# A gated-attention projection: three sparse weight tiles joined into one, and the steps that run beside it moved in the order

**Profiler page.** The page is one execution under the profiler, slowest core; times in us unless marked ns, Lnnn a source line. Parts: engine busy times, 40 slices in busy tenths (PEclk is TensorE's granted clock), DMA queues, the critical chain, the costliest instruction groups (busy, mean ns, idle before and its releaser), DMA issues. The chain is left out here.

```text
span 1798.3 us, 26476 instructions
## 1 busy us (share of the span) xinstructions
PE 1698.9 (94%) x10222; PEld 1448.4 (81%) x10222; DVE 1345.1 (75%) x2521; ACT 847.9 (47%) x1476; POOL 55.4 (3%) x113
## 2 busy tenths in 40 slices
PE   4899999898999999999999998999998999999997
PEld 3788877676888888877788766988897988989997
DVE  6678884876999999968984678699965555765594
ACT  2623335635544443245553565333344467665541
POOL 0910000000000000000000000000000000000000
PEclk9999999999999999999999999999999999999998
DMA  8343441031222226733553333554555454344452
GB/s 318 119 152 125 127 132 51 29 112 70 94 94 94 94 94 220 236 129 129 174 167 119 117 100 113 182 158 152 153 188 178 147 172 151 129 127 134 140 166 81
DMA packets 70150, 245.90 MB, mean 137 GB/s; under 512 B 7951, under 2 KB 9480, under 8 KB 69768
## 3 DMA queue, kind: packets, MB, share of 16 engines
q1 hardware_dynamic: 68024, 241.52, 41.5%
q10 hardware_dynamic: 2000, 2.69, 0.5%
HBM read 242.80 MB, written 1.11 MB: 136 GB/s over the span
## 5 line engine op out<-in xcount | busy, mean ns | idle before, releaser
L462 PE MATMUL banks<-m,weights_high 128*128 128x256 f32 (+1 forms) x4336 | 1045.0, 334 | 31.3 <-DVE weights_low L498 24.7
L462 PEld LDWEIGHTS banks<-m,weights_high 128*128 128x128 f32 x4336 | 737.2, 192 | 124.9 <-issue 23.3
L462 PE MATMUL banks<-m,weights_low 128*128 128x256 f32 (+1 forms) x2168 | 716.8, 331 | 0.0
L498 DVE TENSOR_TENSOR weights_low<-weight_ring,weights_high 128x1024 fp32r<-128x1024 f32 x293 | 355.5, 1222 | 226.8 <-ACT weights_high L493 225.9
L462 PEld LDWEIGHTS banks<-m,weights_low 128*128 128x128 f32 x2168 | 415.4, 192 | 37.5
L493 ACT ACTIVATE weights_high<-weight_ring 128x1024 fp32r<-128x1024 f32 x293 | 309.0, 1057 | 233.2 <-PE banks L462 152.9
L630 DVE SCALAR_TENSOR_TENSOR m<-m,columns 128x189 f32<-128x189 f32 (+4 forms) x856 | 321.8, 450 | 24.9 <-ACT m L570 24.7
L769 DVE SCALAR_TENSOR_TENSOR m<-weight_ring,m 128x1024 bf16<-128x1024 f32 x184 | 225.1, 1223 | 18.0 <-DMA weight_ring<-in_weights 12.2
L569 ACT ACTIVATE m<-banks,columns 128x512 f32<-128x512 f32 (+1 forms) x120 | 83.2, 693 | 303.8 <-PE banks L462 303.7
L462 PE MATMUL banks<-m,weight_ring 128*128 128x256 f32 x704 | 152.1, 379 | 0.0
L462 PEld LDWEIGHTS banks<-m,weight_ring 128*128 128x128 f32 x704 | 133.7, 190 | 18.1
(11 more groups left out here) (395 smaller groups left out, 1580.2 us busy)
## 6 DMA issues: line engine op xcount, KB each, us to landing
weight_ring<-in_weights SPq DMA_DIRECT2D x433, 512.0 KB, 3.7
m<-entering SPq DMA_DIRECT2D x32, 256.0 KB, 3.3
x<-in_tokens SPq DMA_DIRECT2D x1, 2048.0 KB, 14.3
m<-in_cmp_w SPq DMA_DIRECT2D x1, 2048.0 KB, 7.4
m<-in_cond SPq DMA_DIRECT2D x2, 512.0 KB, 4.9
out<-x ACTq DMA_DIRECT2D x8, 128.0 KB, 1.9
columns<-in_columns SPq DMA_DIRECT2D x1, 633.0 KB
m<-in_rg_w ACTq DMA_DIRECT2D x1, 512.0 KB, 3.5
```

Of the source, the lines that this page charges most:

```text
L462: mm = pe.matmul(out, lhsT, rhs, start=p.start and i == 0, stop=p.stop and i == len(passes) - 1)
L498: dve.tensor_tensor(w_lo[:, g % PARTS, :], K.ring[:, PLACE[PRODUCT_BLOCKS[g]] % RING, :], w_hi[:, g % PARTS, :].bitcast(F32), ALU.subtract ...
```

**Timings so far.**

| what | value |
|---|---|
| time, median of 3 runs | 1797.47 us (1797.27 to 1798.88) |
| profiled execution | 1799.98 us, span 1798.3 us |
| TensorE busy | 1698.9 us, 94% of the span |
| VectorE busy | 1345.1 us, 75% |
| ScalarE busy | 847.9 us, 47% |
| one product of a modulation block on VectorE (L769) | x184, 1223 ns mean |
| one low part of a weight block on VectorE (L498) | x293, 1222 ns mean |
| one high part on ScalarE (L493) | x293, 1057 ns mean |

**Reference program.**

```python
def even_features(h, w_in, a1, a2, ab, conv_w, conv_b, gate_b):
    gq, gk, gv, gg, mq, mk, mv, mo, mg = _split(h @ w_in, EVEN_SIZES)
    log_a = [(log_sigmoid((h @ a1[d]) @ a2[d] + ab[d]) / GLA_TAU) for d in range(2)]
    qk = silu(dwconv1d(concatenate([mq, mk], axis=-1), conv_w, conv_b))
    gates = (mg + gate_b).reshape(bsz, t, 4, ML_HEADS)
    ...
    li_f, lf_f = gates[:, :, 0], log_sigmoid(gates[:, :, 1])
    li_b, lf_b = gates[:, :, 2], log_sigmoid(gates[:, :, 3])
def gla_scan(q, k, v, log_a, s0):           # per chunk, each direction
    cum = cumsum(log_a); c_end = cum[:, -1]
    s_new = exp(c_end) * s + einsum(k * exp(c_end - cum), v)
    att = einsum(q, k, exp(cum[t] - cum[s]))   # s <= t
    o = att @ v + (q * exp(cum)) @ s
```

**Change tried.** The narrow weights share one tile now, so the projection has 29 items and 58 ticks. ScalarE takes three tensors out of that one bank: `low`, `li` (with the bias) and `lf` (without it; its bias is added later by one more operation on 36 rows). Steps up to the sums (tick 41) keep their ticks; keys, states, outputs and the end move to earlier ticks and closer together. The gate evictions wait for the half of the keys that reads the buffer they overwrite, no longer for both halves. The 28 modulation blocks of this stage are spread among 26 weight blocks, no longer among 28: two of the 26 are preceded by two modulation blocks.

```diff
-    ("mod0", 48 * KD), ("mod1", 48 * KD), ("even_in", 31 * KD), ...
+    ("mod0", 48 * KD), ("mod1", 48 * KD), ("even_in", 29 * KD), ...
...
-    one(biased(f["low"], 49, "low_one"))
+    def first_rows(act, bank):
+        for name, m in (("low", LOW_ROWS), ("li", MlstmGates.R)):
+            act.activation(f[name][0:m, :], bank[0:m, :], ACT.Identity, bias=K.col("first_b", rows=slice(0, m)), scale=1.0)
+        return act.activation(f["lf"][0:MlstmGates.R, :], bank[64:64 + MlstmGates.R, :], ACT.Copy)
+
+    one(first_rows)
...
-    one(biased(f["li"], 36, "ml_li_b"))
-    one(biased(f["lf"], 36, "ml_lf_b"))
...
-        one(put(f["gg"][:, j, :], ACT.Copy, after=gla.keys_ended))
+        one(put(f["gg"][:, j, :], ACT.Copy, after=lambda j=j: gla.keys_ended(j)))
...
+LOW_AT, LOW_ONE = MH, MH + 16
+LOW_ROWS = 32 + LOW_ONE + 1
...
     DECAYS, DIAGONAL, LEVELS, SPACING = 6, 11, 13, 4
-    SUMS, KEYS, STATES, OUTPUTS, END = 41, (44, 46), (48, 50, 52), (54, 56), 61
+    SUMS, KEYS, STATES, OUTPUTS, END = 41, (42, 45), (47, 48, 50), (51, 53), 57
...
-    def keys_ended(self):
-        return self.keyed.at(2)
+    def keys_ended(self, row):
+        return self.keyed.at(1 + row // 2)
...
-                r = slice(32 * d, 32 * d + 17)
+                r = slice(32 * d, 32 * d + LOW_ONE + 1)
...
-                act.wait_ge(*self.emptied(26))
+                act.wait_ge(*self.emptied(24))
...
     def logarithms(self, act):
         link, e = Link(act, self.step_a), self.e
+        link(act.activation(self.lf, self.lf, ACT.Identity, bias=self.K.col("ml_lf_b", rows=slice(0, self.R)), scale=1.0))
...
-    small = np.zeros((D, 3, P), f32)
-    small[:, 0, 0:16], small[:, 0, 32:48] = v["gla_a1"][0, 0], v["gla_a1"][0, 1]
-    small[:, 1, 0:4], small[:, 1, 32:36] = mg[:, 0:4], mg[:, 8:12]
-    small[:, 2, 0:4], small[:, 2, 32:36] = mg[:, 4:8], mg[:, 12:16]
+    small = np.zeros((D, P), f32)
+    for d in range(2):
+        small[:, 32 * d:32 * d + MH] = mg[:, 8 * d:8 * d + 4]
+        small[:, 32 * d + LOW_AT:32 * d + LOW_ONE] = v["gla_a1"][0, d]
+        small[:, 64 + 32 * d:64 + 32 * d + MH] = mg[:, 8 * d + 4:8 * d + 8]
```

More of the change, by code:

```diff
@@ L63 @@
 SEGMENTS = [
-    ("mod0", 48 * KD), ("mod1", 48 * KD), ("even_in", 31 * KD), ("even_out", 8 * 8), ("up0", 2 * KF * KD),
+    ("mod0", 48 * KD), ("mod1", 48 * KD), ("even_in", 29 * KD), ("even_out", 8 * 8), ("up0", 2 * KF * KD),
     ("down0", 8 * KF), ("ssd_in", 41 * KD), ("ssd_out", 8 * KI), ("up1", 2 * KF * KD), ("down1", 8 * KF),
@@ L124 @@
     ("mod_b0", 48), ("mod_b1", 48), ("mix_g0", 8), ("mix_g1", 8), ("ffn_g0", 8), ("ffn_g1", 8), ("final_g", 8),
-    ("conv_w0", 9 * 44), ("conv_w1", 9 * 44), ("conv_b0", 44), ("conv_b1", 44), ("low_one", 1),
-    ("ml_conv_w", 24), ("ml_conv_b", 8), ("gla_norm", 4), ("ml_norm", 4), ("ml_li_b", 1), ("ml_lf_b", 1),
+    ("conv_w0", 9 * 44), ("conv_w1", 9 * 44), ("conv_b0", 44), ("conv_b1", 44), ("first_b", 1),
+    ("ml_conv_w", 24), ("ml_conv_b", 8), ("gla_norm", 4), ("ml_norm", 4), ("ml_lf_b", 1),
     ("ssd_conv_w", 72), ("ssd_conv_b", 24), ("ssd_d", 16), ("ssd_norm", 16), ("ssd_dt_b", 1), ("ssd_a_log", 1),
@@ L1156, in _ @@
             sync.dma_start(K.cols[:], K.dram["columns"]).then_inc(*loads.up(16))
-            sync.dma_start(a2[0:49, :], K.dram["gla_a2"]).then_inc(*loads.up(16))
+            sync.dma_start(a2[0:LOW_ROWS, :], K.dram["gla_a2"]).then_inc(*loads.up(16))
             load_weights(K, sync, 0)
@@ L1284, in put @@
         return empty
-    def biased(dest, m, bias):
-        return lambda act, bank: act.activation(dest[0:m, :], bank[0:m, :], ACT.Identity,
-                                                bias=K.col(bias, rows=slice(0, m)), scale=1.0)
     def tokens(empty):
@@ L3439, in lay_out @@
     gq, gk, gv, gg, mq, mk, mv, mo, mg = np.split(w, np.cumsum([256, 256, 512, 512, 512, 512, 512, 512]), axis=1)
-    small = np.zeros((D, 3, P), f32)
-    small[:, 0, 0:16], small[:, 0, 32:48] = v["gla_a1"][0, 0], v["gla_a1"][0, 1]
-    small[:, 1, 0:4], small[:, 1, 32:36] = mg[:, 0:4], mg[:, 8:12]
-    small[:, 2, 0:4], small[:, 2, 32:36] = mg[:, 4:8], mg[:, 12:16]
-    parts["even_in"] = [feature_tiles(small[:, 0]), feature_tiles(gq), feature_tiles(gk), token_tiles(gv),
-                        feature_tiles(small[:, 1]), feature_tiles(small[:, 2]), feature_tiles(mq), feature_tiles(mk),
-                        token_tiles(mv), feature_tiles(gg), token_tiles(mo)]
+    small = np.zeros((D, P), f32)
[3 more added lines that the diff above has]
+        small[:, 64 + 32 * d:64 + 32 * d + MH] = mg[:, 8 * d + 4:8 * d + 8]
+    parts["even_in"] = [feature_tiles(small), feature_tiles(gq), feature_tiles(gk), token_tiles(gv), feature_tiles(mq),
+                        feature_tiles(mk), token_tiles(mv), feature_tiles(gg), token_tiles(mo)]
     parts["even_out"] = [feature_tiles(v["even_w_out"][0])]
-    a2 = np.zeros((49, 256), f32)
-    a2[0:16], a2[32:48] = v["gla_a2"][0, 0], v["gla_a2"][0, 1]
-    a2[16], a2[48] = v["gla_ab"][0, 0], v["gla_ab"][0, 1]
+    a2 = np.zeros((LOW_ROWS, 256), f32)
+    for d in range(2):
+        a2[32 * d + LOW_AT:32 * d + LOW_ONE], a2[32 * d + LOW_ONE] = v["gla_a2"][0, d], v["gla_ab"][0, d]
     w = v["ssd_w_in"][0]
@@ L3490, in lay_out @@
     put("final_g", feature_columns(v["final_norm_g"]))
-    cols[[16, 48], COL["low_one"]] = 1.0
     put("ml_conv_w", taps(v["ml_conv_w"][0]))
@@ L3496, in lay_out @@
     gb = v["ml_gate_b"][0]
-    for name, a in (("ml_li_b", 0), ("ml_lf_b", 4)):
-        cols[0:4, COL[name]], cols[32:36, COL[name]] = gb[a:a + 4], gb[8 + a:12 + a]
+    for d in range(2):
+        cols[32 * d + LOW_ONE, COL["first_b"]] = 1.0
+        cols[32 * d:32 * d + 4, COL["first_b"]], cols[32 * d:32 * d + 4, COL["ml_lf_b"]] = gb[8 * d:8 * d + 4], gb[8 * d + 4:8 * d + 8]
     put("ssd_conv_w", taps(v["ssd_conv_w"][0]))
```

**After the run.** The edit hardly moved the run time (+0.24%).

| | before | after |
|---|---|---|
| time, median | 1797.27 us (1791.02 to 1801.18, 17 runs) | 1800.43 us (1796.94 to 1806.56, 17 runs) |
| ratio after to before | | 1.0024, 95% interval 1.0015 to 1.0033 |
| profiled execution | 1799.98 us, span 1798.3 us | 1806.56 us, span 1803.9 us |
| TensorE busy | 1698.9 us | 1692.7 us |

The change made the kernel slower by 0.24%, where it was forecast to make it 4.1 us faster, although TensorE's busy time fell. The 0.24% are some 4.3 us; the two medians alone differ by 3.2 us.

A forecast was written before the change was run, and what follows sets the result against it. TensorE was taken to set the pace, with 10.9 us off its stream. The terms summed as 5.4 + 1.9 - 2.1 - 1.1 = 4.1 us faster: 1793.4 us, range 1789.5 to 1796.8.

The forecast's parts named there:

- Half a tile on TensorE is 2.7 us, and four of them go: Between one level's distances and scores, three half tiles take 8.1 us, 2.7 us each; four off TensorE's stream make 10.9 us.
- Two modulation blocks ahead of one low part cost about 2.1 us: Mid-convolutions, a doubled block puts 2.4 us more on VectorE before a score mask; about 2.1 us reaches TensorE.
- The rival: VectorE falls behind 2.4 us at each of five convolution levels: 9.8 us more, about 1803 us; slower by over 0.2%: 0.07.
- Three evictions for one cost 1.1 us at the start: The first eviction, 0.68 us, becomes three; the high part TensorE waits for stands behind it: about 1.1 us given back.
- VectorE's chain keeps the outputs at 19.2 us after the first state step's copies: First state step to outputs: VectorE's chain stays 19.15 us, so 1.9 us won where 5.4 us were taken out.
- The half tile after the outputs pays in full, 2.7 us: One of two half tiles, before the states and after the outputs, forecast to pay in full, together 5.4 us.

**Why the prediction was wrong.**

The change was forecast to make the kernel 4.1 us faster and made it about 4.3 us slower. The main cause is the order of VectorE's instructions at the end of the projection. The change moved the scaling of the attention's outputs to an even tick, 56, where it stands behind two low parts of the next stage's weights (VectorE's half of the split of a weight block). These wait for the high parts, ScalarE's half, which come after a SiLU of 5.52 us and, for the second, after TensorE's last products; so TensorE, done with its products, waited 4.86 us for the scaling before the closing transposes. With that step alone put one tick earlier the changed kernel took 1793.38 us, 0.16% (0.04% to 0.28%) less than the kernel before, against 0.24% more as changed. With that step alone put one tick later, the kernel before became 0.18% (0.04% to 0.33%) slower. The stretch from the second outputs to the transposes changed by 5.01 us each time.

The Trainium skill (TensorE: Matmul & The Clock Gate, "Architectural detail: the array is 16× 32×32, not 1× 128×128") says that "ACT/DVE are strict FIFO". The trace agrees: the scaling had its root at 291.95 us and began at 302.83 us, with VectorE idle for some 8.5 us of that in front of two other instructions.

Point by point:

- *Half a tile on TensorE is 2.7 us, and four of them go:* right. Where nothing waits, the period of a level of the attention is the same, 16.7 us, and a tick taken out shows as 2.7 to 2.9 us.
- *Two modulation blocks ahead of one low part cost about 2.1 us:* right in place and in size. TensorE waited 0.95 us for the factors and 0.91 us for a mask, once, in the middle of the convolutions; the two levels there took 17.7 and 17.9 us instead of 16.7, together 2.2 us more, and then it caught its rhythm. The rival, that VectorE falls behind by 2.4 us at each of the five levels with convolutions (time about 1803 us), did not come; that the measured 1800.43 us lie nearer to its time is chance.
- *Three evictions for one cost 1.1 us at the start:* right for the wait, which grew from 1.63 to 2.80 us, by 1.17 us. The start as a whole lost more: from the first eviction to the first scores the profiled runs took 28.8 us after and 27.1 us before, 1.7 us more.
- *VectorE's chain keeps the outputs at 19.2 us after the first state step's copies:* right. The copies began at 250.64 us, the outputs at 269.85 us, 19.2 us later. That TensorE would wait there was foreseen (1.99 and 1.88 us). That its clock might fall after those waits was not: this term stood at nothing, and in the profiled run after it was 4.7 us between the two output steps (14.44 us against 9.72 us).
- *The half tile after the outputs pays in full, 2.7 us:* this is the step that failed. The second outputs and the transposes moved apart, from 18.78 to 21.07 us, 2.3 us more instead of 2.7 us less. The prediction counted ticks on TensorE and did not ask what stands ahead of the scaling in VectorE's order once its tick turns from odd to even. It put this wait at nothing, and it was 4.86 us. With the step put back ahead of the low parts the stretch was 16.06 us, 2.7 us less than before, as forecast.

With that one step mended, the measured gain is 2.9 us (0.16% of 1797.5 us, interval 0.7 to 5.0 us) where 4.1 us were forecast: the interval holds the forecast. The profiled run of that kernel shows 2.3 us from the first eviction to the mLSTM (234.6 us against 236.9 us). What is missing there is the start, 1.8 us lost where 1.1 were forecast, and the way from the first state step to the first outputs, 1.1 us won where 1.9 were forecast, because the clock fell there.

From the changed kernel to the one with the step mended the ratios differ by 0.40%, about 7.2 us; 5.0 us of it are the wait, and the other 2 us are no larger than what the two intervals leave open. The clock is the candidate for them. In the profiled run of the changed kernel it was at 1.2 GHz for 10 us after the two earlier waits, at 4.7 us of cost; with the step mended and the same 2.0 us wait it fell sooner and came back sooner, at about 1 us of cost. With products filling the waits the clock did not fall there, in two profiled runs. That is short of a proof: at the start of the projection the changed kernel, those two and the one with the step mended run the same instructions and have the same wait of 2.80 to 2.87 us, and the granted clock fell to 0.50 behind it in the changed kernel and the mended one, and stayed at 1.00 in the two with the products. The wait for the scaling brings it down too: in the three profiled runs that have the 4.86 us wait, the transposes behind it took 3.48 to 3.67 us, in the three without it 1.91 us. In the changed kernel none of that reached the mLSTM: from the transposes to its start it took 6.47 us with the wait and 6.52 us with the step mended. The other two kernels with the wait took 7.06 us (the kernel before with the step put later) and 7.87 us (the one with the products). Over whole runs the granted clock averaged 0.982 in the changed kernel and 0.985 with the step mended, which agrees with the clock as the candidate but does not say where it was lost. So falls follow waits, but not every wait of one length brings one; their cost differs from run to run, and how large it is on average was not settled: the products that filled the waits made the first outputs 3.0 us later and won no time.

**What to carry to other kernels.**

When steps are woven into an engine's instruction order by a counter, a shift that keeps all distances can still change what stands ahead of a step: list, for each engine, the instructions in front of each moved step and what each of them waits for, above all where work prefetched for the next stage is in the same queue. A gap in the chain of a late step can show on the engine that idles ahead of an unrelated instruction (here 8.40 us ahead of a low part). And take the profiled run's own time beside the median before giving a number of it away as the rule.

**What the runs showed of the hardware that was not expected.**

- TensorE's clock fell to 1.2 GHz after short waits: after 1.99 and 1.88 us, with 3.6 us of products between them, it ran at that level (granted clock 0.50) from about 271.0 to 281.2 us. With the scaling one tick earlier it fell already after the first of the two, of 2.00 us, and was back at about 271.5 us. The Trainium skill (TensorE: Matmul & The Clock Gate, "What's actually happening") says that "the default state is throttled, and activity releases the throttle"; these traces agree in that the fall followed waits and was absent where products ran through them (granted clock 1.00 from 264 to 281 us with products put into both waits).
- The same wait can be followed by a fall or not. At the start of the projection four kernels run the same instructions and wait 2.80 to 2.87 us; the granted clock was at 0.50 from 74 to 76 us in two of the profiled runs (the changed kernel and the one with the scaling one tick earlier) and at 1.00 in the other two.
- A plain f32 product of 128 columns shows as two records: 16 products put into the first wait gave 32 of them in 3.84 us, 0.24 us a product.
- From the start of the mLSTM to the end, where no instruction of these kernels was edited, the six profiled runs took from 1483.0 us (1792.4 - 309.4) to 1494.5 us (1806.5 - 312.0). One profile of such a kernel cannot carry a difference of 0.2% in the total; the stage's own steps, compared one by one, can.
